# A hybrid SSD and attention decoder layer on eight cores: another order of work in two stages, and another split of the tokens

### What does this kernel compute?

```python
z, xbc, dt_raw, q, k, v = split(rmsnorm(h) @ w_in)
xbc = silu(causal_dwconv4(xbc)); xs, bm, cm = split(xbc)
dt  = softplus(dt_raw + dt_bias)
y   = ssd_scan(xs, dt, -exp(a_log), bm, cm) + d_skip * xs      # state carried over all earlier tokens
y_ssm = grouped_rmsnorm(y * silu(z))                           # 4 groups of 512
qh, kh = rope(rmsnorm(q)), rope(rmsnorm(k))                    # per head
y_att = sliding_window_attention(qh, kh, v, sinks)             # window 128
h = h + concat(y_ssm, y_att) @ w_out
u = causal_dwconv3(rmsnorm(h) @ w_up); g, u = split(u)
h = h + (silu(g) * u) @ w_down
h = h + sigmoid(rmsnorm(h) @ w_ple_gate) * rmsnorm(p @ w_ple_proj)
```

### What was edited?

Three things change. The plans: 1270, 1102, 914 and 810 tokens for a core of each pair, with NH from 1308, 1098, 920 and 784 to 1272, 1107, 920 and 816 columns, and prefixes of 3 x 424, 8 x 456, 12 x 472 and 15 x 492 tokens. In SSD, fewer fills stand between the transposes (two or three in place of four) and more between the segments of the chunks, and up to two one-matmul sums of a group may be carried on, into the next step's transposes. In attention, the list of events now holds the tails too: a tail goes behind the following unit even where a score lies between, except ahead of a group's first score, where what is pending is done first.

```diff
@@ -47,7 +47,7 @@
     return [(i * w, min(w, n - i * w)) for i in range(parts)]
 
 
-PLANS = [Plan(1306, 109, 4, 3, 3, 436), Plan(1096, 122, 3, 3, 8, 464), Plan(918, 115, 4, 2, 12, 478), Plan(776, 98, 4, 2, 15, 494)]
+PLANS = [Plan(1270, 106, 4, 3, 3, 424), Plan(1102, 123, 3, 3, 8, 456), Plan(914, 115, 4, 2, 12, 472), Plan(810, 102, 4, 2, 15, 492)]
 VARIANTS = range(len(PLANS))
 OWN0 = []
 for _c in range(NCORES):
@@ -1234,12 +1234,12 @@
         fx = [f for f in fills[st] if f[0] == "x"]
         fz = [f for f in fills[st] if f[0] == "z"]
         out = {}
-        for b in (1, 3, 5, 7):
+        for b in (2, 6, 4)[:len(fx) - CPT] if CPT == 4 else (1, 4, 7):
             if fx:
                 out["t", b] = [fx.pop(0)]
         rest = fx + fz
-        for c in (1, CPT - 1):
-            if len(rest) > 2:
+        for c in range(CPT):
+            if len(rest) > 4 or (len(rest) > 2 and not fx and c % 2 == 0 and len(fx) == 0 and st >= 3 * NT):
                 out["e", c] = [rest.pop(0)]
         k, n = 2 * CPT, len(rest)
         for j in range(k):
@@ -1251,6 +1251,7 @@
                 for f in beats(st).get(key, [])] == fills[st]
 
     def pe_ssd():
+        pend = []
         for f in fills[-1]:
             pe_fill(f)
         for st in range(NST):
@@ -1260,13 +1261,15 @@
                     pe_tok(st, b)
                 elif st:
                     pe_yT(st - 1, b - 5)
+                if pend and b:
+                    pe_gn(pend.pop(0))
                 for f in bt.get(("t", b), []):
                     pe_fill(f)
             for c in range(CPT):
                 pe_cbseg(st, c)
                 for f in bt.get(("e", c), []):
                     pe_fill(f)
-            pend = [f for c in range(CPT) for f in bt.get(("e", c), []) if f[0] == "z"]
+            pend += [f for c in range(CPT) for f in bt.get(("e", c), []) if f[0] == "z"]
             for c in range(CPT):
                 for half in range(2):
                     if half:
@@ -1278,10 +1281,10 @@
                         pe_fill(f)
                         if f[0] == "z":
                             pend.append(f)
-                    while len(pend) > 1:
+                    while len(pend) > 2:
                         pe_gn(pend.pop(0))
-            for f in pend:
-                pe_gn(f)
+        while pend:
+            pe_gn(pend.pop(0))
         for i in range(4):
             pe_yT(NST - 1, i)
         for f in fills[NST]:
@@ -1650,16 +1653,32 @@
 
     def att_events():
 
-        ev = [("u", 0, u) for u in range(NU)]
+        ev, late = [], []
+
+        def unit_event(m, u):
+            ev.append(("u", m, u))
+            tail()
+            late.append((m, u))
+
+        def tail():
+            while late:
+                ev.append(("tl", *late.pop(0)))
+
+        for u in range(NU):
+            unit_event(0, u)
         held = None
         for m in range(4):
             for c in range(NQ):
-                us = [("u", m + 1, u) for u in ucut(c)] if m < 3 else []
+                us = list(ucut(c)) if m < 3 else []
                 h = (len(us) + 1) // 2
+                if c == 0:
+                    tail()
                 ev.append(("s0", m, c))
-                ev += us[:h]
+                for u in us[:h]:
+                    unit_event(m + 1, u)
                 ev.append(("s1", m, c))
-                ev += us[h:]
+                for u in us[h:]:
+                    unit_event(m + 1, u)
                 if held:
                     ev.append(("o", *held))
                 held = (m, c)
@@ -1687,50 +1706,33 @@
 
     def pe_att():
         pe_vproj()
-        late = None
         for kind, m, x in EV:
             if kind == "u":
                 pe_unit(m, x)
-                if late:
-                    pe_tail(*late)
-                late = (m, x)
-            elif kind[0] == "s":
-                if late:
-                    pe_tail(*late)
-                    late = None
+            elif kind == "tl":
+                pe_tail(m, x)
+            elif kind == "o":
+                pe_av(m, x)
+            else:
                 pe_score(m, x, int(kind[1]))
-            else:
-                pe_av(m, x)
 
     def act_att():
         act_vproj()
-        late = None
         for kind, m, x in EV:
             if kind == "u":
                 act_unit(m, x)
-                if late:
-                    act_tail(*late)
-                late = (m, x)
-            elif kind[0] == "s":
-                if late:
-                    act_tail(*late)
-                    late = None
+            elif kind == "tl":
+                act_tail(m, x)
+            elif kind == "o":
+                act_row(m, x)
+            else:
                 act_score(m, x, int(kind[1]))
-            else:
-                act_row(m, x)
 
     def dve_att():
-        late = None
         for kind, m, x in EV:
-            if kind == "u":
-                if late:
-                    dve_tail(*late)
-                late = (m, x)
-            elif kind[0] == "s":
-                if late:
-                    dve_tail(*late)
-                    late = None
-            else:
+            if kind == "tl":
+                dve_tail(m, x)
+            elif kind == "o":
                 dve_rowsum(m, x)
                 dve_out(m, x)
 
```

### What did one profiled run look like?

How to read it: one execution, slowest core, us unless ns; L and a number is a source line. 1 busy time by engine, 2 the same in 40 slices (tenths; PEclk the granted TensorE clock), 3 DMA queues, 4 the chain that set the end, 5 groups by cost and what they waited for, 6 DMA issues and landing times.

```text
span 3682.2 us, 45664 instructions; the slowest of 8 cores (3513.2 to 3682.2 us)
## 1 busy us (share of the span) xinstructions
PE 2945.8 (80%) x15182; PEld 1467.6 (40%) x15182; DVE 1468.6 (40%) x2316; ACT 1167.7 (32%) x1983; POOL 875.2 (24%) x926
## 2 busy tenths in 40 slices
PE   0799038767677678767659998999999999999588
PEld 0344024333333333222225543555555555555144
DVE  3567226454555524333311105433443443443053
ACT  2454314444544323444430004311320320330631
POOL 2210212333233404443420001211221220221023
PEclk9899558999897689888859998999999999999789
DMA  9520624111111011111024432333333333323145
GB/s 176 134 57 1 199 65 76 18 28 31 23 30 29 12 29 29 24 18 23 1 47 96 103 70 52 60 69 50 63 68 51 65 63 60 58 41 52 36 79 116
DMA packets 67906, 211.76 MB, mean 58 GB/s; under 512 B 8811, under 2 KB 28139, under 8 KB 62603
## 3 DMA queue, kind: packets, MB, share of 16 engines
q0 software_dynamic: 39872, 140.61, 22.7%
q1 hardware_dynamic: 27779, 67.96, 6.3%
HBM read 338.43 MB, written 10.70 MB: 95 GB/s over the span
## 4 chain that ended last, share of the span: by engine, by line
PE 72%; ACT 9%; DVE 6%; issue 5%; DMA 5%; POOL 2%; DVEq 0%; ACTq 0%; SPq 0%; POOLq 0%
PE psum L1865 21%; PE psum L1913 11%; PE psum L949 9%; PE psum L1786 8%; PE psum L1520 6%; PE psum L380 5%; PE psum L2039 4%; DMA arena<-x_tok 3%; DMA arena<-xT 1%; PE psum L1478 1%; PE psum L1587 1%; POOL arena L1537 1%; DVE arena L997 1%; PE psum L1835 1%; PE psum L1113 1%
## 5 line engine op out<-in xcount | busy, mean ns | idle before, releaser
L1865 PE MATMUL psum<-arena 128*128 128x438 bf16 (+1 forms) x4224 | 784.8, 348 | 6.0 <-DVE arena L1842 6.0
L1865 PEld LDWEIGHTS psum<-arena 128*128 128x128 bf16 x4224 | 412.5, 98 | 377.6 <-issue 10.8
L1888 DVE SCALAR_TENSOR_TENSOR arena<-psum,arena 128x436 f32<-128x436 f32 x528 | 354.3, 671 | 432.5 <-ACT arena L1873 404.7
L1873 ACT ACTIVATE arena<-psum,arena 128x436 f32<-128x436 f32 (+1 forms) x264 | 189.4, 717 | 830.0 <-PE psum L1865 830.0
L949 PE MATMUL psum<-arena 128*128 128x439 bf16 (+1 forms) x1920 | 445.1, 396 | 8.0 <-DMA arena<-w_xbc 8.0
L1913 PE MATMUL psum<-arena 128*128 128x436 bf16 (+1 forms) x2112 | 389.0, 347 | 0.0
L1902 POOL TENSOR_TENSOR arena<-arena 128x436 bf16<-128x436 f32 x132 | 145.5, 1103 | 646.0 <-DVE arena L1888 646.0
L1786 PE MATMUL psum<-arena 128*128 128x436 bf16 x1536 | 285.8, 349 | 14.3 <-DMA arena<-w_out 14.3
L949 PEld LDWEIGHTS psum<-arena 128*128 128x128 bf16 x1920 | 207.8, 109 | 222.5 <-issue 100.1
L1913 PEld LDWEIGHTS psum<-arena 128*128 128x128 bf16 x2112 | 206.1, 98 | 182.2
L1921 DVE TENSOR_TENSOR arena<-arena,psum 128x436 f32<-128x436 f32 (+1 forms) x192 | 116.7, 608 | 265.3 <-PE psum L1913 265.3
(11 more groups left out here) (209 smaller groups left out, 3271.1 us busy)
## 6 DMA issues: line engine op xcount, KB each, us to landing
arena<-w_up POOLq DMA_DIRECT2D x88, 512.0 KB, 7.0
arena<-w_xbc POOLq DMA_DIRECT2D x44, 512.0 KB, 7.7
arena<-w_down POOLq DMA_DIRECT2D x64, 352.0 KB, 4.5
arena<-xT SPq DMA_DIRECT2D x96, 218.0 KB, 4.0
arena<-x_tok SPq DMA_DIRECT2D x18, 1024.0 KB, 7.1
arena<-w_out POOLq DMA_DIRECT2D x16, 1024.0 KB, 8.9
out<-arena SPq DMA_DIRECT2D x16, 653.0 KB, 7.6
arena<-w_z POOLq DMA_DIRECT2D x16, 512.0 KB, 5.3
```

What stands on the lines that cost most here:

```text
L1865: i_ = pe.h.matmul(out=bank(n % 6)[:, 0:w + 2], lhsT=wup[F % NWU][:, k, :], rhs=xg2[:, k, o:o + w + 2], start=k == 0, stop=k == 15)
L1873: ac.h.activation(out=accF[n % 6][:, 0:w], in_=bank(n % 6)[:, 2:2 + w], func=AF.Identity, scale=fw[:, fblk, 2:3], bias=fb[:, fblk:fblk + 1 ...
L1888: ve.h.scalar_tensor_tensor(out=accF[n % 6][:, 0:w], in0=bank(n % 6)[:, 1 - j:1 - j + w], scalar=fw[:, fblk, 1 - j:2 - j], in1=accF[n % 6] ...
```

### How fast was the old version?

| | before |
|---|---|
| device time, median of 3 runs | 3688.78 us (3678.11 to 3744.39) |
| profiled execution, device time | 3686.32 us |
| its span on the slowest core (core 1) | 3682.2 us |
| spans of the eight cores | 3513.2 to 3682.2 us |
| core 1: TensorE busy | 2945.8 us, 80% of the span |
| core 1: VectorE, ScalarE, GpSimd busy | 1468.6, 1167.7, 875.2 us |

### Faster or slower?

Run time went down by 4.2%.

The kernel after took 3645.2 us as the median of four runs (3752.26, 3538.13, 3902.32 and 3534.53) against 3685.06 us before, and 3885.28 and 3516.24 us in two further runs. In some runs here the cores of one die were granted a clearly lower clock and took longer (the runs of 3752, 3885 and 3902 us among these), so times are compared, and cores read, without them. The ratio after to before is then 0.9581, with a 95% interval of 0.9472 to 0.9689: faster by some 4%. The profiled execution took 3538.13 us.

A forecast was written before the change was run, and what follows sets the result against it. TensorE was taken to bound each core, and the last core the kernel. The split left core 4 last at 3614 us; the order took 90 (110 removed, 20 returned), giving 3524, device time some 4 over; predicted 3525, range 3480 to 3580.

The forecast's parts named there:

- Two parts, each set by the core that ends last: Whole kernel: one sum for the split and one for the order, as the core ending last sets the time.
- the 3618 that was forecast for this case: Whole kernel: waits only move to the next semaphore, only the split counts, core 4 last, about 3618 us; within 2%: 0.06.
- The late tails lose nearly all of their wait: Attention, core 4: TensorE's 66 us wait for GpSimd's squares ahead of the tails nearly all goes.
- part comes back there: Attention scores: part of the tails' removed wait returns, since ScalarE has the same work; no size given.
- More fills (projections for the next step) between the segments cover most of the wait ahead of these: SSD, core 4: two more fills between the segments cover most of the 52 us wait for the exponentials.
- The carried sums cover most of the wait ahead of the sums over a group: SSD, core 4: carried sums cover most of the 42 us wait for the squares ahead of the group sums.
- 20 us given back at the transposes: SSD transposes: with fills taken away they stand bare against ScalarE's copies, some 2 us a step, 20 us in all.
- Core 4 ends last at 3524 us: Core 4, last at about 3614 us after the split, ends at about 3524; cores 1, 2 and 7 at 3490 to 3515.
- its narrower prefix tiles 14 us: Prefix of core 4: it keeps its 920 columns and loses about 14 us of prefix.
- 81 us for the 36 columns that core 1 loses: Core 1, all stages: 36 of 1308 columns fewer take about 81 us, 2.25 us a column of TensorE's busy 2946 us.
- 90 us forecast for the order: New order, counted on core 4: 110 us of TensorE's waits removed and 20 given back, 90 us.
- the sum made for core 4: Core 4: about 3614 us at the new split, 90 us off for the order, ending at about 3524 us.

### Why was the prediction right, and which of its steps were not?

The kernel went from 3679 us to between 3516 and 3538. The forecast was 3525 us, with 3480 to 3580 as its range, and 0.93 for faster by over 2%. There are two main causes. The new order of work took time from every core: in attention TensorE no longer waits ahead of the tails (the two small matmuls that need GpSimd's square), which at the same split made that stage 82 to 88 us shorter on core 1 and 67 on core 2, and in SSD the sums over a group, carried on into the next step, made that stage some 43 us shorter on both as long as the fills kept their old places (the new ones took this back on core 1). And the new split took 36 of 1308 columns from core 1, which had ended last. The new split alone took 3612 us (67 less), the new order alone 3584 us (95 less), the whole change 144 to 163 less.

**Two parts, each set by the core that ends last: right in its form, not in the core.** The forecast for the old order at the new split was cores of the four pairs at 3600, 3607, 3614 and 3588 us, so core 4, of the third pair, last. Measured with the split alone: 3561 to 3567 for the first pair, 3596 to 3608 for the second, 3531 to 3544 for the third, 3560 to 3570 for the fourth. The time, 3612 us, was close to the 3618 that was forecast for this case, but it came from the second pair.

**The late tails lose nearly all of their wait: right, and the largest term of the order.** On core 4 the wait ahead of the tails went from 66.2 to 4.7 us and the two waits ahead of the scores rose from 38 to 58 us; the forecast had said that part comes back there. With the same split, attention on core 1 took 536.6 us in the old order and 448.8 to 454.4 in the new, for the same 1736 matmuls. Busy times of the two stages (old order, then new, both at the new split; us of PE, PEld, DVE, ACT, POOL; granted clock; DMA share; GB/s):

```profile
1299.50:1836.00 536.50, 388.00 (x1736) 156.00 (x1736) 183.54 (x260) 231.31 (x431) 214.43 (x219) 0.82 0.14 24
```
```profile
1305.00:1759.00 454.00, 360.39 (x1736) 154.80 (x1736) 212.89 (x260) 226.08 (x431) 237.24 (x219) 0.84 0.16 28
```

TensorE's idle time fell from 148.5 to 93.6 us (536.5 - 388.0 and 454.0 - 360.4), and its busy time from 388.0 to 360.4. A third of the gain is thus busy time, which the forecast had put at nothing. The same matmuls of 424 columns took 360 ns on average in place of 379, while the shortest took 342 in both. The granted clock rose from 0.82 to 0.84; by the ratio of the two, busy time would fall by only some 9 us (an estimate, 388.0 x 0.02 / 0.84), so how the rest came about is open.

**More fills (projections for the next step) between the segments cover most of the wait ahead of these: wrong.** Of 52 us of wait ahead of the segments on core 4 most was to be covered. It fell to 34 there, and the moved fills cost more elsewhere than this. With the fills back in their old places, and only the sums of the groups carried on, SSD on core 1 took 732 us in place of 775, and on core 2 637, within the 631 to 642 of the new places. On core 1 the new places had taken the wait ahead of the segments from 81 to 58 us, but raised that for ScalarE ahead of the transposes from 7 to 23 and that for VectorE ahead of the chunk products from 12 to 31. The step that failed is that a fill was counted as TensorE's work alone. It also gives ScalarE a Silu, and between two Exps this makes ScalarE load its function table twice, 1.28 us each; loads in SSD on core 1 rose from 64 to 102. With the same places but the Silus kept out from between the Exps, they fell to 54, the wait ahead of the segments from 58 to 20 us, SSD from 775 to 689, and the kernel to 3455 us in one run. That experiment takes away the loads and, with them, ScalarE's waits for VectorE ahead of those Silus; the loads are 48 x 1.283 = 62 us of ScalarE, those waits fell from 107 to 16 us, and how the 86 us part between the two causes was not separated. It also leaves open whether the new places pay by themselves once the Silus are out of the way. The Trainium skill, "ScalarE: Activation LUTs", section "What ACT_TABLE_LOAD costs", puts a table load at 1283 ns, as the rows here, and adds some 1380 ns of draining for a total of about 2.66 us. The timeline here shows no such gap: 0.01 to 0.02 us between the operation before, the load, and the operation after it. The measurement decides, 1.28 us a load.

**The carried sums cover most of the wait ahead of the sums over a group: right.** It fell from 42 to 13 us on core 4 and from 60 to 16 on core 1. With the old places of the fills this alone took SSD on core 1 from 775.4 (old order, new split) to 732.1 us, and on core 2 from 680.4 to 637.4.

**20 us given back at the transposes: too small a term, and not only there.** On core 4 the transposes' wait rose from 4.5 (split alone) to 17 us, by 12. The forecast did not name the chunk products: their waits for ScalarE, VectorE and GpSimd rose by 26 us, and those ahead of the products that open the segments by 4. So some 43 us came back of the 46 that the segments and the group sums had given up (18 and 28). TensorE's idle time in SSD of core 4 fell only from 158 to 154 us; the 23 us that the stage lost there are nearly all busy time, 409.7 to 390.8 us, at a granted clock of 0.86 in place of 0.82.

**Core 4 ends last at 3524 us: wrong by 78.** It ended at 3446. The forecast gave its narrower prefix tiles 14 us; the prefix fell by 97. The missing term is a load. At 478 tokens a tile the last block of tokens has 94 rows, at 472 it has 88. With 478 put back into the kernel after, core 4's prefix took 1256 us again and the kernel 3559 us with core 4 last. With 480, so 96 rows, it took 1175 and the kernel 3517. The trace of before had shown it: in the prefix of core 4 ScalarE waited 130.8 us for x_tok, and 35 to 43 us on the cores of the other pairs.

```profile
ACT arena L239 <- DMA arena<-x_tok: 130.8, 16, 30.1
```

The Trainium skill, "DMA: Bandwidth & Descriptors", section "Why a DMA increments its semaphore by 16 and not by 1", states that a transfer is spread over the largest number of DMA engines, at most 16, that divides the outer dimension of both sides. By that page 94 rows get 2 engines, 88 get 11 and 96 get 16. The traces agree in what follows from it, as 478 is slow and both 472 and 480 are not; the count of engines itself was not read from them.

**81 us for the 36 columns that core 1 loses: too small.** The split alone took 112 to 118 us from its pair (3561 to 3567 from about 3679). The rate of 2.25 us a column counted TensorE's busy time only. The whole span is 3682 / 1308 = 2.8 us a column, and that gives 101 us; it is likely, but not shown, that the idle time shrinks with the columns because the operations of ScalarE and VectorE do. The rest lies in two stages. Attention fell by 28 us with the split alone, where 2.75% of 564 would be 15.5, which fits with one block of 128 queries less (1272 columns are 10 blocks, 1308 were 11; 1736 matmuls in place of 1800). And the stage of norm and time step fell from 155 to 140 us, where 2.75% would be 4.

**The total was met in part by luck.** The 3525 us stood on core 4 (3524 and 4 over the span; the sum itself gives 3528), and core 4 ended 78 us below it. The cores that end last now are those of the second and the fourth pair. For the second pair both sums held: 3607 us forecast at the new split and 3606 to 3608 measured, 90 us forecast for the order and 94 to 106 measured (to 3502 to 3512 us at a mean granted clock of 0.917 to 0.918; it was 3530 and 3534 at 0.904 to 0.909). For the fourth they cancelled: 3588 us was forecast at the new split and 3564 to 3570 measured on its slower core, and the order brought some 55 us, not 90. On core 4 it brought 98 (3544 to 3446), of which attention gave 62 and SSD 23, on core 1 some 80. So the time agrees with the forecast because two other pairs ended close to the sum made for core 4.

### What carries over to other kernels?

Before work is moved on one engine, list what it drags along on the others. A matmul group that brings a Silu is badly placed between Exps, and the count of table loads in the profile tells it in one line. When a pipeline is balanced over cores, look for a wait that one pair has and its peers do not (131 us against 35 to 43 here): here it belonged to that pair's tile size, and a tile could be made larger and faster by a better count of rows. A one-instruction dependent step, as the tail or the group sum here, was best taken one large unit later, even across a piece of other work.

### What did the runs show of the hardware?

- A load of 94 rows of 8 KB (752 KB) held up what came behind it: the mask load issued next landed after 13.7 us, against 1.8 us behind 96 rows (768 KB), which themselves landed in 5.0 us. Over 12 tiles, with the wait ahead of the first matmul (102 and 69 us), this made 82 us of the prefix.
- A table load cost ScalarE 1.28 us, with no drain seen around it. Places of work that brought 38 more of them in one stage, and more waits of ScalarE for VectorE with them, turned a gain of 43 us into none.
- With TensorE's short waits filled, its matmuls were also faster: in attention of core 1 the same 1736 matmuls were busy for 360 in place of 388 us, at a granted clock of 0.84 in place of 0.82. The ratio of the two clocks alone would give some 9 of these 28 us (an estimate).
